# Two modulated openings of a product reordered: scale ahead of the root, half a block on GpSimd, splits and low parts in another order

### What does this kernel compute?

```python
def rmsnorm(x, g):
    xf = x.astype(jnp.float32)
    y = xf * lax.rsqrt(jnp.mean(xf * xf, axis=-1, keepdims=True) + EPS)
    return (y * g.astype(jnp.float32)).astype(x.dtype)

def modulate(x, g, shift, scale):
    return rmsnorm(x, g) * (1 + scale[:, None, :]) + shift[:, None, :]

def reference(...):
    x = first_block(x, ...)
    return second_block(x, ...)

def second_block(...):
        ...
        h = modulate(x, norm_mix_g[l], shift1, scale1)
        proj = h @ w_in[l]
        ...
        x = x + gate1[:, None, :] * (merged @ w_out[l])
        h2 = modulate(x, norm_ffn_g[l], shift2, scale2)
        x = x + gate2[:, None, :] * peer_ffn(h2, peer_wq[l], peer_sub_keys[l], peer_u[l], peer_v[l])
    return rmsnorm(x, norm_final_g)
```

### What does the change do?

In both openings a block is first multiplied by the scale, which needs no root, and then one operation per half multiplies by the inverse root and adds the shift (`scaled`, `rooted`). In the first opening GpSimd scales the right half of each block and VectorE the left; the squares go to another place, so that they do not write where the scaled values lie. The order of VectorE's work also changes: in the first opening one split stands between scaling and root for each block, block 0 is modulated ahead of the closing of block 1, block 0's low parts are taken ahead of block 1's norm, the splits of pieces two, three and four stand further back, and block 1's low parts come ahead of the fourth split. In the second opening the first split stands ahead of the first root, and two splits, not one, follow the second root.

```diff
@@ -292,6 +292,7 @@
         g_rest = scratch[:, 1152:1408]
 
         squares = cut(8192, B, D)
+        moba_squares = cut(14336, B, D)
         x_end, gate2, final_gain, y_end = cut(2048, B, D), cut(4096, D), cut(5120, D), cut(6144, B, D)
         square_end = cut(8192, D)
         hidden = arena[:, :].rearrange("p (n t) -> p n t", t=S)
@@ -650,6 +651,10 @@
                     load(gain, rows(g2_in[0]), g2_loaded)
                     load(moba["pw"], pool_w_in, moba_loaded)
                     load(moba["ps"], pool_scale_in, moba_loaded)
+                    for b in range(B):
+                        pool.wait_ge(x_half, 4 * l + 2 * b + 2)
+                        pool.tensor_tensor(moba["h"][:, b, COLS:D], x_tok[:, b, COLS:D], moba["mod"][:, 1, COLS:D],
+                                           ALU.mult).then_inc(h_scaled, 1)
                 for i in range(ADA_UNITS):
                     n = ADA_UNITS * l + i
                     wait_put(pool, [layers[l]["ada"][i // 2]])
@@ -1319,7 +1324,7 @@
 
             def mean_square(b):
 
-                link(act.activation(moba["h"][:, b], x_tok[:, b], ACT.Square, accum_out=small[:, 8 + b:9 + b]))
+                link(act.activation(moba_squares[:, b], x_tok[:, b], ACT.Square, accum_out=small[:, 8 + b:9 + b]))
                 act.activation(small[:, 40 + b:41 + b], small[:, 8 + b:9 + b], ACT.Sqrt, bias=small[:, 5:6],
                                scale=1.0 / D).then_inc(dev_ready, 1)
 
@@ -1773,14 +1778,21 @@
 
                 link(dve.scalar_tensor_tensor(out=scale, in0=scale, scalar=1.0, in1=gain, op0=ALU.add, op1=ALU.mult))
 
-            def modulate_block(h, scale, shift, b):
-
+            left, right = slice(0, COLS), slice(COLS, D)
+
+            def scaled(h, scale, b, c):
+
+                note(dve.tensor_tensor(h[:, b, c], x_tok[:, b, c], scale[:, c], ALU.mult))
+
+            def rooted(h, shift, b, others=0):
+
+                settle()
                 inverse_root(small[:, 40 + b:41 + b], small[:, 42 + b:43 + b])
-                x = x_tok[:, b]
-                pair_of_operations(
-                    lambda c: dve.scalar_tensor_tensor(out=h[:, b, c], in0=x[:, c], scalar=small[:, 42 + b:43 + b], in1=scale[:, c],
-                                                       op0=ALU.mult, op1=ALU.mult),
-                    lambda c: dve.tensor_tensor(h[:, b, c], h[:, b, c], shift[:, c], ALU.add), h_half)
+                if others:
+                    dve.wait_ge(h_scaled, others)
+                for c in (left, right):
+                    dve.scalar_tensor_tensor(out=h[:, b, c], in0=h[:, b, c], scalar=small[:, 42 + b:43 + b],
+                                             in1=shift[:, c], op0=ALU.mult, op1=ALU.add).then_inc(h_half, 1)
 
             def close_layer(l):
 
@@ -1801,23 +1813,35 @@
                     gain_scale(moba["mod"][:, 1])
                 take_block(l, 0)
                 norm_block(l, 0)
+                if l == DEPTH - 1:
+                    scale, shift = moba["mod"][:, 1], moba["mod"][:, 0]
+                    dve.wait_ge(x_half, 4 * l + 2)
+                    scaled(moba["h"], scale, 0, left)
+                    pieces_behind(out, 1)
+                    rooted(moba["h"], shift, 0, 1)
+                    take_block(l, 1)
+                    for u in turned[0:2]:
+                        evacuate_only(u)
+                    norm_block(l, 1)
+                    dve.wait_ge(x_half, 4 * l + 4)
+                    scaled(moba["h"], scale, 1, left)
+                    pieces_behind(out, 2)
+                    rooted(moba["h"], shift, 1, 2)
+                    pieces_behind(out, 3)
+                    dve.wait_ge(h_half, 4)
+                    dve.sem_inc(h_ready, 1)
+                    dve.sem_inc(ln_used, 1)
+                    for u in turned[2:4]:
+                        evacuate_only(u)
+                    pieces_behind(out, RING)
+                    return
                 pieces_behind(out, 1)
                 take_block(l, 1)
-                if l == DEPTH - 1:
-                    dve.wait_ge(x_half, 4 * l + 2)
-                    modulate_block(moba["h"], moba["mod"][:, 1], moba["mod"][:, 0], 0)
-                    norm_block(l, 1)
                 for u in turned[0:2]:
                     evacuate_only(u)
                 pieces_behind(out, 3)
-                if l == DEPTH - 1:
-                    dve.wait_ge(x_half, 4 * l + 4)
-                    modulate_block(moba["h"], moba["mod"][:, 1], moba["mod"][:, 0], 1)
-                    dve.wait_ge(h_half, 4)
-                    dve.sem_inc(h_ready, 1)
-                else:
-                    norm_block(l, 1)
-                    dve.wait_ge(x_half, 4 * l + 4)
+                norm_block(l, 1)
+                dve.wait_ge(x_half, 4 * l + 4)
                 dve.sem_inc(ln_used, 1)
                 pieces_behind(out, RING)
                 for u in turned[2:4]:
@@ -1977,35 +2001,21 @@
             split_ahead(out[0].pieces_done)
             wait_put(dve, out[0:1])
 
-            left, right = slice(0, COLS), slice(COLS, D)
-
-            def scaled(b, c):
-                note(dve.tensor_tensor(peer["h"][:, b, c], x_tok[:, b, c], moba["mod"][:, 4, c], ALU.mult))
-
-            def rooted(b):
-
-                settle()
-                inverse_root(small[:, 40 + b:41 + b], small[:, 42 + b:43 + b])
-                if b:
-                    dve.wait_ge(h_scaled, 1)
-                for c in (left, right):
-                    dve.scalar_tensor_tensor(out=peer["h"][:, b, c], in0=peer["h"][:, b, c], scalar=small[:, 42 + b:43 + b],
-                                             in1=moba["mod"][:, 3, c], op0=ALU.mult, op1=ALU.add).then_inc(h_half, 1)
-
+            scale, shift = moba["mod"][:, 4], moba["mod"][:, 3]
             for b in range(B):
-                scaled(b, left)
+                scaled(peer["h"], scale, b, left)
             evacuate_only(out[1])
             wait_put(dve, out[1:2])
-            scaled(0, right)
-            rooted(0)
+            scaled(peer["h"], scale, 0, right)
             pieces_behind(out, 1)
+            rooted(peer["h"], shift, 0)
             evacuate_only(out[2])
             wait_put(dve, out[2:3])
             dve.sem_inc(x_ready, 1)
             for u in E["hT"][0:2]:
                 evacuate_only(u)
-            pieces_behind(out, 3)
-            rooted(1)
+            pieces_behind(out, 2)
+            rooted(peer["h"], shift, 1, B + 1)
             pieces_behind(out, RING)
             for u in E["hT"][2:4]:
                 evacuate_only(u)
```

### Where does the old version spend its time?

How to read it: one execution, slowest core, us unless ns; L and a number is a source line. 1 busy time by engine, 2 the same in 40 slices (tenths; PEclk the granted TensorE clock), 3 DMA queues, 4 the chain that set the end, 5 groups by cost and what they waited for, 6 DMA issues and landing times.

```text
span 1584.0 us, 30009 instructions
## 1 busy us (share of the span) xinstructions
PE 1521.7 (96%) x10653; PEld 1325.5 (84%) x10654; DVE 1094.8 (69%) x2204; ACT 812.7 (51%) x1362; POOL 80.9 (5%) x111
## 2 busy tenths in 40 slices
PE   6999999999999989999999999999999999999997
PEld 5877877897787768777999999999998888888886
DVE  3666666656667485458589996777778888865555
ACT  3665465456547544455466665444444444445454
POOL 1000600100010100000000000000000000000000
PEclk9999999999999999999999999999999999999999
DMA  6553653657456656435545545444444445475552
GB/s 244 180 181 114 225 187 134 219 186 240 140 185 192 221 179 237 145 116 193 191 139 172 180 167 197 159 159 159 159 159 159 167 164 167 165 250 192 192 193 99
DMA packets 78501, 281.42 MB, mean 178 GB/s; under 512 B 9409, under 2 KB 11489, under 8 KB 77153
## 3 DMA queue, kind: packets, MB, share of 16 engines
q1 hardware_dynamic: 74176, 261.97, 49.1%
q0 software_dynamic: 4256, 18.56, 3.5%
HBM read 277.31 MB, written 2.14 MB: 176 GB/s over the span
## 4 chain that ended last, share of the span: by engine, by line
PE 80%; DVE 14%; ACT 2%; issue 2%; DMA 0%; POOL 0%; ACTq 0%; DVEq 0%; POOLq 0%
PE banks L708 23%; PE banks L710 22%; PE banks L709 22%; DVE w_lo L1564 5%; PE banks L1144 3%; PE banks L905 2%; PE banks L864 1%; PE banks L825 1%; PE banks L803 1%; PE banks L915 1%; PE banks L914 1%; PE banks L849 1%; DVE arena L2071 1%; PE banks L913 1%; ACT w_hi L1223 1%
## 5 line engine op out<-in xcount | busy, mean ns | idle before, releaser
L1223 ACT ACTIVATE w_hi<-raw 128x1024 fp32r<-128x1024 f32 x456 | 474.0, 1042 | 541.9 <-PE banks L710 520.6
L1564 DVE TENSOR_TENSOR w_lo<-raw,w_hi 128x1024 fp32r<-128x1024 f32 x456 | 547.2, 1205 | 262.4 <-ACT w_hi L1223 258.9
L708 PE MATMUL banks<-w_hi,xT_hi 128*128 128x512 f32 (+2 forms) x1156 | 450.1, 389 | 16.8 <-DVE w_lo L1564 10.8
L710 PE MATMUL banks<-w_hi,xT_lo 128*128 128x512 f32 (+2 forms) x1156 | 443.2, 383 | 0.0
L709 PE MATMUL banks<-w_lo,xT_hi 128*128 128x512 f32 (+2 forms) x1156 | 442.5, 383 | 0.0
L708 PE MATMUL banks<-xT_hi,w_hi 128*128 128x256 f32 x1360 | 388.1, 285 | 3.9 <-issue 2.0
L709 PE MATMUL banks<-xT_lo,w_hi 128*128 128x256 f32 x1360 | 384.6, 283 | 0.0
L710 PE MATMUL banks<-xT_hi,w_lo 128*128 128x256 f32 x1360 | 384.5, 283 | 0.0
L708 PEld LDWEIGHTS banks<-w_hi,xT_hi 128*128 128x128 f32 x1156 | 218.2, 189 | 63.6 <-DVE w_lo L1564 8.7
L708 PEld LDWEIGHTS banks<-xT_hi,w_hi 128*128 128x128 f32 x1360 | 260.6, 192 | 5.9 <-issue 5.2
L709 PEld LDWEIGHTS banks<-xT_lo,w_hi 128*128 128x128 f32 x1360 | 260.8, 192 | 0.2
(11 more groups left out here) (204 smaller groups left out, 1282.4 us busy)
## 6 DMA issues: line engine op xcount, KB each, us to landing
raw<-stream SPq DMA_DIRECT2D x490, 512.0 KB, 3.6
arena<-ln_in POOLq DMA_DIRECT2D x4, 1024.0 KB, 5.3
arena<-x_spill POOLq DMA_DIRECT2D x3, 1024.0 KB, 9.6
arena<-mod_rows POOLq DMA_DIRECT2D x2, 1536.0 KB, 8.6
raw<-stream SPq DMA_DIRECT2D x6, 256.0 KB, 4.0
arena<-g_in POOLq DMA_DIRECT2D x3, 512.0 KB, 11.9
raw<-stream SPq DMA_DIRECT2D x8, 160.0 KB, 2.4
arena<-arena POOLq DMA_DIRECT2D x2, 512.0 KB, 5.3
```

The costliest lines, as they stand in the source:

```text
L708: pe.matmul(out, stationary[0], moving[0], start=first, stop=False, **k)
L710: return pe.matmul(out, stationary[1], moving[0], start=False, stop=last, **k)
L1223: act.activation(part(w_hi[:, s]), part(half_raw(s), True), ACT.Copy).then_inc(piece_hi, 1)
L1564: dve.tensor_tensor(part(w_lo[:, s]), part(half_raw(s), True), part(w_hi[:, s].bitcast(F32)), ALU.subtract).then_inc(piece_lo, 1)
```

### How long did it take before?

| what | value |
|---|---|
| median of three runs | 1588.88 us (1587.37 to 1590.92) |
| profiled execution, its own time | 1586.35 us |
| its span | 1584.0 us |
| TensorE matmul busy | 1521.7 us, 96% |
| VectorE busy | 1094.8 us, 69% |
| ScalarE busy | 812.7 us, 51% |
| GpSimd busy | 80.9 us, 5% |
| granted TensorE clock, mean | 0.996 |

### What was predicted before the run?

VectorE, busy almost without a gap, was taken to set the order in which TensorE gets its pieces. The kernel before plus the delay, 1588.9 + 5.5, gave 1594.4 us, 1590.5 to 1598 us in 8 of 10 cases.

### What happened to the run time?

Slower: a run takes 0.51% more time than it did.

The changed kernel takes 1597.2 us (median of 5 runs, 1594.44 to 1599.59), the kernel before 1588.88 us (5 runs, 1587.24 to 1591.11): a ratio of 1.0051 with a 95% interval of 1.0033 to 1.007, about 8 us slower. The profiled execution took 1594.44 us, with a span of 1591.7 us against 1584.0 us and a mean granted clock of 0.995 against 0.996.

The account below looks back on a forecast made before the run.

Parts of the forecast that it names:

- The direction and the cause: First opening: VectorE's order brings splits later than TensorE wants them; slower 0.73, within 0.2% 0.18, faster 0.09.
- The chain: First opening: piece two ready at 582.4 (wanted at 578.2), three at 585.3, four at 590.4; ends near 591.8, 5.6 us late.
- The term that was too small: First opening: GpSimd multiplies beside VectorE, first modulation about 1.9 us sooner, a split priced at 1.2 us.
- its own terms: First opening 5.6 us late; second opening 0 to 0.4 us lost; 5.5 us was added to 1588.9 us.
- The second opening: Gains about 1 us of its 2.66 us wait, returns it at piece three, split behind the rooted pair: 0 to 0.4 us lost.
- The delay is not given back: After the openings: what follows is TensorE's own work, so the delay is carried to the end, 5.5 us.

### Why was the prediction right, and one term too small?

A split is VectorE's operation that makes the low part of one weight piece; TensorE cannot finish its work on a piece without it. The first modulated opening is where the product behind the first modulation starts.

**The direction and the cause held.** The change makes the kernel slower because it moves three weight splits, and block 1's norm, to later places in VectorE's order while TensorE needs them at once. The new order with the old arithmetic took 1598.64 us, 1.0059 of the kernel before (1.0046 to 1.0073); the new arithmetic in the old order took 0.9999 of it (0.999 to 1.0008). The whole change took 1.0051 (1.0033 to 1.007), 1597.2 us, 8.3 us over the kernel before. Forecast were 1594.4 us, 5.5 us over it, with a range of 1590.5 to 1598 us.

**The chain was read as it ran.** The forecast had the first block's low parts end near 577.4 and the first product open near 576.8, then a stall until piece two's split behind block 1's norm, a shorter wait for piece three and a last one for piece four. The trace shows the low parts ending at 578.25, the first product at 577.91, piece two at 584.08 after a wait of 4.32 us, piece three with hardly any, and piece four at 592.21 after 2.78 us. In the kernel before, the fourth piece began at 584.84; 0.2 us of the differences is that the later trace runs that much behind. Piece three had no wait to show because piece two ran at the 1.2 GHz level (last section) until piece three's split was done.

**The term that was too small: a split beside GpSimd.** The forecast let GpSimd multiply beside VectorE at no cost: the first modulated half was to come about 1.9 us sooner, and the split of piece two was priced at 1.2 us. The two splits beside GpSimd took 2.29 us each where a split alone takes 1.22 us, 2.14 us more together. TensorE's wait for the first modulated half fell by 1.0 us only, from 4.48 to 3.48 us; with GpSimd's work taken out, and the right halves left unscaled, it fell by 2.07 us, to 2.41 us. In that kernel both splits took 1.22 us, and the fourth piece's first product came 22.31 us behind the start of block 0's second norm operation instead of 24.54 us (17.38 us in the kernel before).

That the forecast came as near as it did is in part luck. Without GpSimd's work the delay of the first opening was 4.93 us, where the forecast had 5.6 us; with it, 7.16 us. So, as far as one execution of each kernel shows, the order was sized some 0.7 us too high and GpSimd 2.2 us too low. The sum also adds 5.5 us where its own terms, 5.6 us and 0 to 0.4 us, make 5.6 to 6 us.

The rows show how the two engines meet. GpSimd's operation is recorded from 569.17 to 570.93, the split from 569.73 to 572.02: it ends 1.09 us behind GpSimd, near the 1.22 us that a split needs by itself. The second pair does the same, with 1.08 us (582.95 and 584.03). And GpSimd's operation takes 1.76 us where it starts beside VectorE's scaling (569.12 to 569.81), which has both its inputs in SBUF, but 1.27 us in the second opening, beside an operation that reads PSUM and keeps its own 1.29 us. This is what engines that take turns would show.

**What offloading gave.** Half a block's scaling is 0.6 to 0.7 us of VectorE; handing it over lengthened the split beside it by 1.07 us. Scaling ahead of the root did shorten VectorE's work by about 0.6 us a block. It is not what shortened TensorE's first wait: that fell from 4.48 to 3.45 us with the new order and the old arithmetic, and rose to 5.01 us with the new arithmetic in the old order, behind the longer split. In that last kernel VectorE's fourth split ended 17.54 us behind the norm operation, against 17.32 us in the kernel before: the longer split took the gain. The fourth piece came 0.8 us later than in the kernel before (18.16 against 17.38 us), as TensorE ran at a granted clock of 0.50 behind its wait.

**How the order's cost divides.** With the three late splits alone put back, the fourth piece's first product came 20.58 us behind the norm operation instead of 24.54 us, and the time fell to 1.0029 of the kernel before (1.0018 to 1.0041). So 3.96 us go with the place of the splits, about 1.1 us of them because the split of piece two no longer meets GpSimd. Of the 3.2 us that are left above 17.38 us, 0.78 us are there with the new arithmetic in the old order too. The other 2.4 us go with block 1's norm: TensorE ran the first three pieces without a wait and then stood 3.63 us for block 1's modulated half. The norm comes behind block 0's low parts, which wait 1.86 us for ScalarE's copy of the high parts, which in turn waits behind block 1's deviation. With this copy put ahead of that deviation in the changed kernel, the wait vanished and the fourth piece came 1.5 us sooner. These sizes are rough: each is from one execution, with TensorE's clock low in different places, and no run put the norm alone back. Having low parts sooner does not help when the norm that opens the next block has to wait for them.

**The second opening was forecast rightly.** It was said to gain about 1 us at its start and lose it again at the third piece, 0 to 0.4 us in all. The wait at its start fell from 2.66 to 1.75 us, a wait of 1.08 us came at the third piece, and the opening took 19.70 us against 19.36 us.

**The delay is not given back.** The first opening lost 7.16 us and the second 0.34 us; they make 7.5 us, and the span of the profiled execution grew by 7.7 us. That what follows is TensorE's own work, so that nothing downstream absorbs the delay, was right. The medians are 8.3 us apart: the profiled execution was the fastest of the changed kernel's five, and what the others lost beyond it no trace shows.

### What carries over to other kernels?

Where one engine feeds another out of one in-order queue, an operation moved into a wait moves everything behind it: check, for each piece that the consumer takes, when it is ready in the new order and when it is wanted, and keep those that the consumer takes without a pause (here three splits of 1.2 us) ahead of work that it needs later. Work handed from VectorE to GpSimd was not free where a VectorE operation with two SBUF inputs ran beside it; price it by what it does to its neighbour (1.07 us here for 0.6 us saved; an operation that reads PSUM kept its 1.29 us). A wait that a split of 1.2 us fills is no place for one that grows to 2.3 us: here the root was ready at 570.59 us, and the split begun ahead of it kept VectorE until 572.02 us.

### What did the runs show of the hardware that was not expected?

A TensorE that waits in the middle of a product can lose more than the wait. Busy time by stretch of the changed kernel, the six products of the second piece, behind the wait of 4.32 us (the granted clock stands behind POOL's column):

```profile
584.10:586.80 2.70, 2.70 (x6) 1.80 (x6) 2.55 (x3) 0.00 (x0) 1.81 (x4) 0.50 0.60 194
```

The granted clock was 0.50, the 1.2 GHz level, and the piece took 2.75 us where an undisturbed piece takes 1.37 us. Here it cost 0.14 us at most, as the third split ended at 586.69 anyway. In the kernel with the new order and the old arithmetic it fell on the third piece (2.69 us) and on most of the fourth, where nothing hid it, and that kernel was slower than the whole change on the profile (span 1596.4 us against 1591.7 us). How much of a run is spent at the low level differs between executions: the changed kernel's five runs had mean granted clocks of 0.991 to 0.995 and times of 1599.59 to 1594.44 us, a wider spread than the 1587.24 to 1591.11 us of the kernel before. That the clock makes all of this spread was not tried.
